# A transformer block on one core: the retention heads' ends in token halves, and the feed-forward loop entered without a border on TensorE

### What does this kernel compute?

```
h2 = rms_norm(x)                                   # feed-forward layer, D_FF = 2816
up = causal_depthwise_conv(h2 @ w_up, ffn_dw_w)    # 3 taps along the tokens
gate, val = split(up)
x = x + (silu(gate) * val) @ w_down

proj = rmsnorm(x) @ w_in_a                         # retention, 8 heads, q and k 128, v 256 wide
o = retention(rope(q), rope(k), v)                 # chunkwise, o normalised over its 256 columns
y = (o * silu(gate)) @ w_out_a
x = x + rmsnorm(y)
```

### What does the change do?

Feed-forward: in `ffn_first` unit j = 1 goes to `TBB` (gate) and `OBB` (value), so PE waits for no bank there, and ACT and DVE read those banks (`up_bank`). The five warm matmuls are gone. On PE the loop begins without the border and waits only for `cv0_0`, the last reading of `PB` by unit j = 0. ACT and DVE keep their borders. Inside the loop the down steps wait for `y3_7` of the turn before, where they waited for `lo2_1`.

Retention: the end of a head is worked by token halves. After `gate(1,0)` PE transposes both feature halves of token half 0, and after `gate(1,1)` both of half 1. ACT and DVE make high and low parts of token half 0 for both feature halves at once (`hi_0`, `lo_0`), and of half 1 in two pieces. The out-projection does the tiles m = 0, 1, 2 for token half 0 and then for half 1 (`out_half`). Tile 2 and the further even tiles lie in `OBB`, the odd ones in `TBB`. The transposes `vt1_0` go to `OB[1]` and don't wait for ACT; `vt1_1` goes to `TB[0]` and waits for `vt0_0`.

```diff
+        def up_bank(b, j, i):
+            return FF_OUT[b] if i is None and j else PB[b]
...
-            pe.start(ph, "norm2" if ph == "ffn_first" else None)
+            pe.start(ph, {"ffn_first": "norm2", "ffn_loop": "ffn_first", "ffn_last": None}[ph])
+            if ph == "ffn_loop":
+                pe.tiles_of = None
+                pe.e.wait_ge(dve_done, done_in("dve", "ffn_first", "cv0_0"))
...
-                            free(0, s, j, i)
-                            dense(pe, PB[0], slot, 0, HH, HL, f"g{s}_{j}")
+                            if i is not None:
+                                free(0, s, j, i)
+                            dense(pe, up_bank(0, j, i), slot, 0, HH, HL, f"g{s}_{j}")
...
-                            pe.e.wait_ge(dve_done, at_last(pe, "dve", "lo2_1", i))
+                            pe.e.wait_ge(dve_done, at_last(pe, "dve", f"y3_{KT - 1}", i))
...
-                if steps[0][0] == "up":
-                    warm(pe, TBB, 5)
...
-        RET_OUT = [PB[0], PB[1]] + [TBB, OBB] * 3
+        RET_OUT = [PB[0], PB[1]] + [OBB, TBB] * 3
+        VALUE_BANKS = [[TB[0], TB[1]], [OB[1], TB[0]]]
...
+            def out_half(m, h, slot, name):
+                cols = slice(h * HALF, (h + 1) * HALF)
+                for f in range(2):
+                    c = f * 1024 + m * P
+                    mm, first = mm3(pe, RET_OUT[m][:, cols], WH[slot][:, c:c + P], WL[slot][:, c:c + P],
+                                    yH[:, f, cols], yL[:, f, cols], f == 0, f == 1)
...
-                        pe.e.wait_ge(act_done, at_mark(pe, "act", f"vt{f - 1}_{g}" if f else f"kt{g}", i))
-                        pe.e.wait_ge(dve_done, at_mark(pe, "dve", f"v{f}", i))
-                        transposes(pe, TB[g], lambda b: vR[:, f, b * P:(b + 1) * P],
+                        if (f, g) != (1, 0):
+                            pe.e.wait_ge(act_done, at_mark(pe, "act", "vt0_0" if f else f"kt{g}", i))
+                        transposes(pe, VALUE_BANKS[f][g], lambda b: vR[:, f, b * P:(b + 1) * P],
...
-                for f in range(2):
-                    for g in range(2):
-                        pe.e.wait_ge(dve_done, at_mark(pe, "dve", f"yt0_{g}" if f else f"on{4 * g + 3}", i))
-                        transposes(pe, TB[g], lambda b: on[:, b, f * P:(f + 1) * P],
-                                   range(4 * g, 4 * g + 4), f"ot{f}_{g}")
-                    if f == 0:
+                for h in range(2):
+                    if h:
                         gate(1, 1, slot, i)
+                    pe.e.wait_ge(dve_done, at_mark(pe, "dve", f"on{4 * h + 3}", i))
+                    for f in range(2):
+                        if h:
+                            pe.e.wait_ge(dve_done, at_mark(pe, "dve", f"yt{f}_0", i))
+                        transposes(pe, TB[f], lambda b: on[:, b, f * P:(f + 1) * P],
+                                   range(4 * h, 4 * h + 4), f"ot{f}_{h}")
...
+                for h in range(2):
+                    pe.e.wait_ge(dve_done, at_mark(pe, "dve", ("lo_0", "lo1_1")[h], i))
+                    for m in range(3):
+                        out_half(m, h, slot, f"d{m}" if h else None)
+                for m in range(3, KT):
+                    if m > 3:
                         pe.e.wait_ge(dve_done, at_mark(pe, "dve", f"y{m - 2}", i))
```

More of the change, by code:

```diff
@@ L1651, in body @@
                                 continue
[L1652 to L1655 removed]
+                            if i is not None:
+                                free(0, s, j, i)
+                            dense(pe, up_bank(0, j, i), slot, 0, HH, HL, f"g{s}_{j}")
+                            if i is not None:
+                                free(1, s, j, i)
+                            dense(pe, up_bank(1, j, i), slot, 1, HH, HL, f"v{s}_{j}")
                     else:
@@ L1711, in body @@
                         e.activation(carry[:, 4 * (s // 2) + 2 * j + 0:4 * (s // 2) + 2 * j + 0 + 1], epsc[:, 0:1], ACT.Copy)
-                        e.activation(G[:, j, :], PB[0][:, :], ACT.Copy, scale=tap(tile, 2, i)).then_inc(act_done, act.mark(f"ag{s}_{j}"))
+                        e.activation(G[:, j, :], up_bank(0, j, i)[:, :], ACT.Copy, scale=tap(tile, 2, i)).then_inc(act_done, act.mark(f"ag{s}_{j}"))
                         act.e.wait_ge(pe_done, at_mark(act, "pe", f"v{s}_{j}", i))
                         e.activation(carry[:, 4 * (s // 2) + 2 * j + 1:4 * (s // 2) + 2 * j + 1 + 1], epsc[:, 0:1], ACT.Copy)
-                        e.activation(V[:, j, :], PB[1][:, :], ACT.Copy,
+                        e.activation(V[:, j, :], up_bank(1, j, i)[:, :], ACT.Copy,
                                               scale=tap(FF_TILES + tile, 2, i)).then_inc(act_done, act.mark(f"av{s}_{j}"))
@@ L1897, in gate @@
                 mm.then_inc(pe_done, pe.mark(f"g{f}{h}"))
+            def out_half(m, h, slot, name):
[4 more added lines that the diff above has]
+                                    yH[:, f, cols], yL[:, f, cols], f == 0, f == 1)
+                    if pe.fresh:
+                        first.then_inc(unit_begun, 1)
+                        pe.fresh = False
+                if name:
+                    mm.then_inc(pe_done, pe.mark(name))
             def body(i, u0):
@@ L1989, in turned_values @@
                     e.activation(vr[:, 4 * g:4 * g + 4, f * P:(f + 1) * P],
-                                 TB[g][:, :].rearrange("p (b n) -> p b n", n=P), ACT.Copy).then_inc(
+                                 VALUE_BANKS[f][g][:, :].rearrange("p (b n) -> p b n", n=P), ACT.Copy).then_inc(
                                      act_done, act.mark(f"vt{f}_{g}"))
@@ L2007, in body @@
                                  bias=epsc[:, 0:1]).then_inc(act_done, act.mark(f"root{h}"))
+                gate(1, 0, i)
+                act.e.wait_ge(dve_done, at_mark(act, "dve", "yt1_0", i))
+                e.activation(yH[:, :, 0:HALF], yt[:, :, 0:HALF], ACT.Copy).then_inc(act_done, act.mark("hi_0"))
+                gate(1, 1, i)
                 for f in range(2):
-                    gate(1, f, i)
                     act.e.wait_ge(dve_done, at_mark(act, "dve", f"yt{f}_1", i))
-                    e.activation(yH[:, f, :], yt[:, f, :], ACT.Copy).then_inc(act_done, act.mark(f"hi{f}"))
+                    e.activation(yH[:, f, HALF:S], yt[:, f, HALF:S], ACT.Copy).then_inc(act_done, act.mark(f"hi{f}_1"))
             with e.Fori(0, RET_HEADS - 1) as i:
@@ L2120, in body @@
                     statistics(h, i)
[L2121 to L2132, removed]
+                for h in range(2):
+                    cols = slice(h * HALF, (h + 1) * HALF)
+                    gate(1, h, i)
+                    for f in range(2):
+                        if f or not h:
+                            dve.e.wait_ge(act_done, at_mark(dve, "act", f"g{f}{h}", i))
+                        dve.e.wait_ge(pe_done, at_mark(dve, "pe", f"ot{f}_{h}", i))
+                        e.tensor_tensor(yt[:, f, cols], TB[f][:, :], sgr[:, f, cols], ALU.mult).then_inc(
+                            dve_done, dve.mark(f"yt{f}_{h}"))
+                    for part, name in ((slice(0, 2), "_0"),) if h == 0 else ((slice(0, 1), "0_1"), (slice(1, 2), "1_1")):
+                        dve.e.wait_ge(act_done, at_mark(dve, "act", f"hi{name}", i))
+                        e.tensor_tensor(yL[:, part, cols], yt[:, part, cols], yH[:, part, cols].bitcast(F32),
+                                        ALU.subtract).then_inc(dve_done, dve.mark(f"lo{name}"))
                 e.wait_ge(cleared, KT)
```

13 lines of the change are left out of this document (2 added, 11 removed).

### What does the profiler show before the change?

How to read it: one execution, slowest core, us unless ns; L and a number is a source line. 1 busy time by engine, 2 the same in 40 slices (tenths; PEclk the granted TensorE clock), 3 DMA queues, 4 the chain that set the end, 5 groups by cost and what they waited for, 6 DMA issues and landing times.

```text
span 2873.3 us, 35595 instructions
## 1 busy us (share of the span) xinstructions
PE 2754.4 (96%) x13508; PEld 2204.9 (77%) x13524; DVE 1602.8 (56%) x1975; ACT 685.3 (24%) x1246; POOL 325.1 (11%) x310
## 2 busy tenths in 40 slices
PE   8989988999999999999999999999999999999996
PEld 6757756778888888877888888888776888888774
DVE  7765553545555445564554554454466666666654
ACT  2233341211111111121011011011033434444431
POOL 0699800000000000021000000000000000000000
PEclk9999999999999999999999999999999999999998
DMA  4211212234343433424222222222233222222131
GB/s 169 88 59 59 73 45 103 88 117 163 134 165 138 146 146 117 162 101 161 73 73 88 77 81 76 88 73 73 88 132 132 74 73 75 86 76 74 55 128 63
DMA packets 48634, 286.61 MB, mean 100 GB/s; under 512 B 6592, under 2 KB 6720, under 8 KB 18624
## 3 DMA queue, kind: packets, MB, share of 16 engines
q1 hardware_dynamic: 21776, 118.50, 11.8%
q0 software_dynamic: 14544, 105.91, 10.8%
q10 hardware_dynamic: 12256, 61.39, 5.6%
HBM read 248.03 MB, written 29.36 MB: 97 GB/s over the span
## 4 chain that ended last, share of the span: by engine, by line
PE 85%; DVE 9%; ACT 3%; issue 2%; DMA 1%; DVEq 0%; ACTq 0%; SPq 0%
PE PB L241 12%; PE PB L243 12%; PE PB L242 12%; PE OBB L241 9%; PE OBB L243 9%; PE OBB L242 9%; PE TBB L784 3%; PE TBB L241 2%; PE TBB L242 2%; PE TBB L243 2%; PE PB L833 2%; PE OBB L898 2%; PE PB L839 1%; PE OBB L893 1%; DVE on L2079 1%
## 5 line engine op out<-in xcount | busy, mean ns | idle before, releaser
L241 PE MATMUL PB<-HH,WH 128*128 128x512 f32 x1488 | 586.1, 394 | 25.7 <-DVE A L555 9.2
L243 PE MATMUL PB<-HH,WL 128*128 128x512 f32 x1488 | 581.8, 391 | 0.0
L242 PE MATMUL PB<-HL,WH 128*128 128x512 f32 x1488 | 581.7, 391 | 0.0
L241 PE MATMUL OBB<-HH,WH 128*128 128x512 f32 x1024 | 417.2, 407 | 7.6 <-DVE WL L257 5.2
L243 PE MATMUL OBB<-HH,WL 128*128 128x512 f32 x1024 | 402.1, 393 | 0.0
L242 PE MATMUL OBB<-HL,WH 128*128 128x512 f32 x1024 | 401.7, 392 | 0.0
L241 PEld LDWEIGHTS PB<-HH,WH 128*128 128x128 f32 x1488 | 281.1, 189 | 91.6 <-issue 28.5
L242 PEld LDWEIGHTS PB<-HL,WH 128*128 128x128 f32 x1488 | 281.0, 189 | 60.1 <-issue 1.9
L243 PEld LDWEIGHTS PB<-HH,WL 128*128 128x128 f32 x1488 | 280.8, 189 | 58.9
L257 DVE TENSOR_TENSOR WL<-RAW,WH 128x2048 fp32r<-128x2048 f32 x101 | 234.6, 2323 | 65.3 <-DMA WH<-units 31.8
L2319 POOL DMA_DIRECT2D WH<-units x85 | 45.6, 536 | 1886.0 <-PE PB L241 1132.0
(11 more groups left out here) (350 smaller groups left out, 3981.8 us busy)
## 6 DMA issues: line engine op xcount, KB each, us to landing
RAW<-units SPq DMA_DIRECT2D x85, 1024.0 KB, 4.7
WH<-units POOLq DMA_DIRECT2D x85, 1024.0 KB, 5.1
gs<-units ACTq DMA_DIRECT2D x16, 1024.0 KB, 4.8
gu<-gs ACTq DMA_DIRECT2D x16, 1024.0 KB, 3.9
RAW<-gu SPq DMA_DIRECT2D x16, 1024.0 KB, 4.9
WH<-gu POOLq DMA_DIRECT2D x16, 1024.0 KB, 5.3
tmpd<-xr SPq DMA_DIRECT2D x112, 64.0 KB, 2.0
A<-xT SPq DMA_DIRECT2D x4, 1024.0 KB, 9.5
```

The lines of the kernel that those rows point to most:

```text
L241: first = pe.e.matmul(out, wh, xh, start=start, stop=False)
L242: pe.e.matmul(out, wh, xl, start=False, stop=False)
L243: return pe.e.matmul(out, wl, xh, start=False, stop=stop), first
```

### How fast was the old version?

| | us |
|---|---|
| median of 3 runs (2872.38 to 2877.82) | 2874.92 |
| the profiled execution | 2874.93 |
| its span, first to last instruction | 2873.3 |
| feed-forward, first group: first matmul | 550.06 |
| feed-forward loop: first matmul | 604.80 |
| retention loop: first matmul | 1315.10 |
| one head of the retention loop | 105.7 |
| mean granted TensorE clock (share of full speed) | 0.988 |

### What was expected?

PE, busy for 96% of the span, was taken as the bound, so only removed PE stops pay. Feed-forward 12.1 + retention 12.8 = 24.9 us off 2874.93 gave 2850.0 us, own range 2847 to 2853, wider range 2843 to 2860.

### What happened to the run time?

The kernel now needs 0.96% less time.

| | before | after |
|---|---|---|
| median, us | 2874.78 (4 runs) | 2847.22 (4 runs, 2846.62 to 2848.35) |
| span of the profiled execution | 2873.3 | 2845.0 |

The ratio is 0.9904, with a 95% interval of 0.9887 to 0.9921. The forecast was 2850.0 us, in a range of 2843 to 2860.

A forecast was written before the change was run, and what follows sets the result against it.

The forecast's parts named there:

- Unit 1's banks and the border: Feed-forward: other banks for unit 1 save 2.83 us, no border 8.16, clock 1.39, less 0.3 at the entry; sum 12.1 us.
- The entry: PE's entry into the feed-forward loop without the border: a cost of 0.3 us, bounds 0 and 2.88 us.
- The clock: Low granted clock (0.52) after the stop at the feed-forward loop's entry goes with the stop: 1.39 us saved.
- The entry stalls: Rival: PE can't enter the feed-forward loop in stride, costing 5.65 us instead of 0.3; 2855.4 us, chance 13%.
- Heads: Retention heads: 0.45 + 0.74 + 1.14 - 0.69 = 1.64 us saved in each of seven, 1.3 in the last.
- The new wait: Out-projection's fifth tile: PE waits 0.69 us per head for DVE's addition of tile 2.
- the covers: Time by which DVE's low parts are ready before PE's out-projection needs them: 1.3 us first half, 1.0 us second.
- No new wait: Rival: the fifth tile's wait doesn't show, so 8 x 0.69 = 5.5 us more are gained; 2844.5 us, chance 10%.
- the halves only move the waits: Rival: the second half's low part comes 2.6 us later, so retention heads gain nothing; 2862.8 us, chance 9%.
- The weight transfer sets the new wait: Rival: DVE's low part in the out-projection waits 4.73 us per head for its weight load; 2887.8 us, chance 4%.
- The two terms: The forecast's two savings: feed-forward 12.1 us and retention 12.8 us.

### Why was the prediction right, step by step?

- *Unit 1's banks and the border*: 12.65 us against 12.1. Three sizes were off. The entry: I took 0.3 us, it cost nothing (0.22 us from start to start). The clock: I took the stretch's length of 3.20 us for the time of 8 matmuls, but the ninth starts at 608.16, so they took 3.36, and the low clock cost 1.54 us, not 1.39. The restart after the first stop: the second product starts 0.31 us behind the first, 0.08 more than in the stream. These make 0.3 + 0.15 + 0.08 = 0.53 of the 0.55. The kernel before:

```profile
575.08 0.39 PE L242 MATMUL PB<-HL,WH 128*128 128x512 f32 x1
...
608.16 0.40 PE L243 MATMUL PB<-HH,WL 128*128 128x512 f32 x1
```

- *The entry stalls* (rival): it falls by the 0.22 us. The Trainium skill ("Runtime: NRT & Kernel Launch", Instruction fetch mechanics) spoke for a stall at a taken branch to a page outside the fetched window; the trace shows none at this branch, and no run shows whether its target lay outside.
- *Heads*: 1.80 us against 1.64, and 1.43 in the last against 1.3. PE's time in the three places of the loop's first head, before and after: the value transposes 2.21 and 1.70, from the output transposes to the out-projection 7.96 and 7.14, the out-projection 23.33 and 22.88. That is 0.51 (forecast 0.45), 0.82 (0.74), and 0.45 (1.14 - 0.69 = 0.45). The new wait is 0.69 exactly, the covers are 1.6 and 1.2 (forecast 1.3 and 1.0). The 0.16 left over lies in the first two places, where a stop went and none came; a restart of some 0.1 us saved at each is the likely reason. Put back alone was only the values' wait, and only the new wait was taken away alone; the other two terms rest on these rows.
- *No new wait* and *the halves only move the waits* (rivals): both fall by the rows of the head.
- *The weight transfer sets the new wait* (rival): no; DVE's row of the low part has no bracket.
- *Not foreseen*: less low clock at the two entries, a gain of 4.5 us; the differential attention, a loss of 3.4; 0.45 gained ahead of the feed-forward's norm. The two terms were 0.55 + 1.3 = 1.85 us short, and with these three that makes the 3.4 us by which the profiled execution (2846.62) came in below 2850.0. That the three nearly cancel is luck.

### What carries over to other kernels?

Write the gain of an edit as brackets on the bounding engine, less the next wait in the two chains that meet there; both chains can be added up from rows to 0.1 us. When such a wait appears, look for the work that stands in its chain without need (here a split of weights between two additions) before undoing the edit. Judge an edit of a microsecond or two by the stretch in which it lies, not by the median of the whole kernel.

### What did the runs show of the hardware?

- The same stop is followed by a low clock in one kernel and not in another. At the retention's entry PE stands 2.72 us in both. Before, the clock was then 0.52; after, in a stretch of the same length:

```profile
1302.00 0.49 PE L241 MATMUL OBB<-HH,WH 128*128 128x512 f32 x1 [2.72 <-DVE WL L257]
```

```profile
1302.00:1308.40 6.40, 6.40 (x28) 5.33 (x29) 6.24 (x6) 0.00 (x0) 5.12 (x6) 1.00 0.54 188
```

  28 products instead of 16. The three kernels with the border in the feed-forward had a low clock there (2.9, 1.3 and 1.6 us lost), the six kernels without it and with that stop had none, the kernel after in both its profiles. What decides it is not shown.
- The length of PE's program changed waits 1600 us later: a transfer of instructions, whose place follows that program, made one issue of SP three times as long, a copy land late, DVE wait 1.3 us and PE 0.93. Six products of no use took it away. The Trainium skill ("Runtime: NRT & Kernel Launch", Instruction fetch mechanics) calls the cost of going on to the next block of instructions mostly hidden. PE's rows show no wait while that transfer ran (2236.19 to 2237.76), so for PE itself the trace agrees; for the copies on another queue it was not hidden.
